# Three low-weight subtractions of the opening move from VectorE to GpSimd

**Profile.** The page is one execution under the profiler, slowest core; times in us unless marked ns, Lnnn a source line. Parts: engine busy times, 40 slices in busy tenths (PEclk is TensorE's granted clock), DMA queues, the critical chain, the costliest instruction groups (busy, mean ns, idle before and its releaser), DMA issues.

```text
span 1236.8 us, 25760 instructions
## 1 busy us (share of the span) xinstructions
PE 1218.0 (98%) x9364; PEld 1132.1 (92%) x9364; DVE 895.2 (72%) x1671; ACT 692.4 (56%) x1271; POOL 179.9 (15%) x215
## 2 busy tenths in 40 slices
PE   9999999999999989999999999999999999999997
PEld 7899999999999889999989999888889979888887
DVE  7697688878546869888756667977555797877553
ACT  7666356555434656555545555777444586777442
POOL 1433150000112333000010004100011105000010
PEclk9999999999999999999999999999999999999999
DMA  8223258766553346556654454666656523665662
GB/s 293 79 87 121 86 172 228 208 194 201 186 156 120 103 121 207 184 185 195 215 168 138 136 154 135 204 185 184 187 184 197 188 86 116 196 185 183 195 191 74
DMA packets 60546, 205.00 MB, mean 166 GB/s; under 512 B 6145, under 2 KB 14769, under 8 KB 60465
## 3 DMA queue, kind: packets, MB, share of 16 engines
q1 hardware_dynamic: 56144, 199.51, 52.1%
q10 hardware_dynamic: 4320, 4.38, 1.1%
HBM read 199.67 MB, written 4.19 MB: 165 GB/s over the span
## 4 chain that ended last, share of the span: by engine, by line
PE 89%; DVE 7%; ACT 3%; issue 1%; POOL 0%; DVEq 0%; ACTq 0%
PE bank L334 27%; PE bank L330 21%; PE bank L332 16%; PE bank L333 16%; DVE cb L708 2%; DVE w_lo L279 1%; PE bank L1694 1%; PE bank L1707 1%; ACT sm_s L1774 1%; PE bank L1717 1%; ACT w_hi L270 1%; DVE sm_d L1732 0%; ACT sm_d L1774 0%; PE bank L1508 0%; PE bank L2600 0%
## 5 line engine op out<-in xcount | busy, mean ns | idle before, releaser
L279 DVE TENSOR_TENSOR w_lo<-raw,w_hi 128x1024 fp32r<-128x1024 f32 (+1 forms) x356 | 459.3, 1292 | 161.6 <-ACT w_hi L270 160.8
L270 ACT ACTIVATE w_hi<-raw 128x1024 fp32r<-128x1024 f32 (+1 forms) x356 | 384.9, 1084 | 205.3 <-PE bank L334 198.4
L334 PE MATMUL bank<-x,w_lo 128*128 128x256 f32 (+2 forms) x1752 | 496.0, 283 | 0.0
L332 PE MATMUL bank<-x,w_hi 128*128 128x272 f32 (+2 forms) x1240 | 357.1, 288 | 0.0
L333 PE MATMUL bank<-x,w_hi 128*128 128x272 f32 (+2 forms) x1240 | 352.4, 284 | 0.0
L334 PEld LDWEIGHTS bank<-x,w_lo 128*128 128x128 f32 x1752 | 328.8, 188 | 0.1
L332 PEld LDWEIGHTS bank<-x,w_hi 128*128 128x128 f32 x1240 | 233.2, 188 | 2.2 <-DVE w_lo L279 0.6
L333 PEld LDWEIGHTS bank<-x,w_hi 128*128 128x128 f32 x1240 | 233.1, 188 | 0.4
L330 PE MATMUL bank<-x,w_hi 128*128 128x512 f32 x512 | 181.5, 397 | 0.0
L330 PE MATMUL bank<-m,w_hi 128*128 128x512 f32 x448 | 155.4, 390 | 0.0
L334 PE MATMUL bank<-m,w_lo 128*128 128x256 f32 x512 | 144.2, 282 | 0.0
(11 more groups left out here) (361 smaller groups left out, 1810.2 us busy)
## 6 DMA issues: line engine op xcount, KB each, us to landing
raw<-w_up SPq DMA_DIRECT2D x88, 512.0 KB, 4.1
raw<-w_mlp_up SPq DMA_DIRECT2D x64, 512.0 KB, 4.2
raw<-w_mlp_down SPq DMA_DIRECT2D x64, 512.0 KB, 4.1
raw<-w_down SPq DMA_DIRECT2D x32, 704.0 KB, 4.1
raw<-w_mix_in SPq DMA_DIRECT2D x28, 512.0 KB, 4.1
raw<-w_moba_in SPq DMA_DIRECT2D x24, 512.0 KB, 4.0
raw<-w_swa_in SPq DMA_DIRECT2D x12, 512.0 KB, 3.6
raw<-w_mix_out SPq DMA_DIRECT2D x8, 512.0 KB, 3.5
```

Of the source, the lines that this page charges most:

```text
L270: nc.scalar.activation(w_hi[:, slot, 0:WIDTHS[g]], raw[:, slot, 0:WIDTHS[g]], ACT.Copy).then_inc(hi_ready, 1)
L279: nc.vector.tensor_tensor(w_lo[:, slot, 0:WIDTHS[g]], raw[:, slot, 0:WIDTHS[g]], w_hi[:, slot, 0:WIDTHS[g]].bitcast(F32), ALU.subtract).th ...
L332: nc.tensor.matmul(out, whi, xh, start=(chunk == 0), stop=False)
L334: mm = nc.tensor.matmul(out, wlo, xh, start=False, stop=end)
```

**Timings so far.**

| | us |
|---|---|
| median of three runs | 1239.96 |
| lowest, highest | 1238.63, 1240.32 |
| the profiled execution, its own time | 1238.6 |
| its span in the profile | 1236.8 |

**Task.**

```python
def even_mixer(h, w_in, conv_a_w, dn_conv_w, a_log, dt_bias, dn_norm_w, w_out):
    p = h @ w_in
    a_gate_in, a_gate_out, a_h, qkv, z, beta_raw, alpha_raw = jnp.split(p, splits, -1)
    y_a = a_gate_out * causal_dwconv(a_gate_in * a_h, conv_a_w)
    qkv = jax.nn.silu(causal_dwconv(qkv, dn_conv_w))
    q, k, v = jnp.split(qkv, 3, -1)
    ...
    q = l2_norm(q) * (DN_HEAD_DIM ** -0.5)
    k = l2_norm(k)
    ...
    o = rms_norm(gated_delta_rule(q, k, v, beta, g), dn_norm_w) * jax.nn.silu(z)
    return jnp.concatenate([y_a, y_b], -1) @ w_out
```

**Modification.** Three of the subtractions of the opening, those of pieces 6, 7 and 8 (the seventh to the ninth), leave VectorE's order: the calls `rest(3)`, `rest(4)` and `rest(5)`. GpSimd makes them in a new function, `pool_rest`, with the same operands: two before its first square and one behind it. As the counter `lo_ready` runs in order, GpSimd waits for piece 5's low part, which VectorE makes, and VectorE waits for piece 8's low part, which GpSimd makes, before it does piece 9's.

```diff
+        def pool_rest(pool, g):
+
+            slot = g % RING
+            pool.wait_ge(hi_ready, g + 1)
+            pool.wait_ge(lo_ready, g)
+            nc.gpsimd.tensor_tensor(w_lo[:, slot, 0:WIDTHS[g]], raw[:, slot, 0:WIDTHS[g]],
+                                    w_hi[:, slot, 0:WIDTHS[g]].bitcast(F32), ALU.subtract).then_inc(lo_ready, 1)
...
             evict_conv(0)
             evict_z(0)
-            rest(3)
             conv(0, between=1)
-            rest(4)
             evict_z(1)
             conv(1, between=2)
-            rest(5)
             conv(2)
             evict_conv(3)
+            dve.wait_ge(lo_ready, lin.piece0 + 6 + AHEAD)
             rest(6)
             conv(3)
             rest(7)
...
-            for u in range(4):
+            pool_rest(pool, 3 + AHEAD)
+            pool_rest(pool, 4 + AHEAD)
+            squares(0)
+            pool_rest(pool, 5 + AHEAD)
+            for u in range(1, 4):
                 squares(u)
```

**Estimate beforehand.** TensorE, busy 98% of the span, was taken as the bound. 3.40 us saved against about 7 us of blocking and late taps gave 3.9 us of delay: 1239.96 + 3.9 = 1243.9 us, range 1240.0 to 1247.0.

**Effect.** Run time stayed within half a per cent, up by 0.41%.

The changed kernel took 1245.47 us in the median of 13 runs (1241.35 to 1247.47), the kernel before 1239.96 us beside it. The ratio is 1.0041 with an interval of 1.0033 to 1.0048: slower by 0.41%, or some 5 us, and clear of noise. The profiled execution is one of 1245.47 us; its span is 1243.7 us, against 1236.8 before.

A forecast was written before the change was run, and what follows sets the result against it.

The forecast's parts named there:

- The place: Before the sums of squares, TensorE waits 0.9 us on `relv`; VectorE's gain up to that, and any loss, reaches TensorE.
- GpSimd's price: Each moved 128x1024 subtraction takes GpSimd 2.40 us, from a 128x1088 product's 2.55; it holds the engine about 2.33.
- The exclusion: GpSimd and VectorE instructions with two SBUF operands shut each other out until done; each move blocks taps up to 2.33 us.
- The sum: Up to `relv`: 3.40 us saved, about 7 us of blocking and late taps paid; middle taken, 3.9 us late.
- The dead heat: Piece 7 and VectorE's second tap ask together: tap first, `relv` 3.4 to 3.5 us late; GpSimd first, 4.4 us.
- signs of being right: GpSimd subtractions about 2.4 us; taps over 2 us; `relv` at 39.5 to 41; wait 4 to 5 us; later times shifted.
- The new wait and the queues: VectorE's wait for piece 8 costs nothing; tiles 6 to 8 don't wait, and loads land ahead of ScalarE's roundings.
- What becomes of the delay: After the sums of squares, the whole 3.9 us delay counts to the end: 1243.9 us; chance 0.58.
- the third rival: TensorE, behind its hole, runs 4.9 us at half rate; 2.5 us added, 1246.4; chance 0.14.
- Without exclusion: Opening: the engines don't exclude each other, `relv` at 35.65, 0.8 us saved, 1239.2; chance 0.08.
- given back later: TensorE's later delta-rule waits shrink or taps slip better: up to 1.5 us less or more, about 1241.5; chance 0.16.
- GpSimd's 4 us a piece: GpSimd takes 4 us for each moved piece: 3.9 + 5, or 1248.9; chance 0.04.

The follow-up runs named there:

- the clearings: Changed kernel with each GpSimd subtraction replaced by three clearings of the same buffer, some 2.4 us, reading nothing; median 1240.02 us beside 1239.27 of before.
- kernel with a hole made by VectorE: Kernel before, with VectorE's subtraction of piece 10 made three times and GpSimd as before; median 1244.43 us beside 1239.98, ratio 1.0040.
- the filled kernel: Changed kernel with 26 idle TensorE products in the hole ahead of the sums of squares; median 1242.82 us beside 1239.98 of before, then 1242.74 beside 1238.89.
- piece 6 alone: Changed kernel with only piece 6 left on GpSimd, pieces 7 and 8 back on VectorE; median 1241.00 us beside 1239.27 of before, ratio 1.0012.

**Why the prediction was right and where it was off.**

**The place.** Right. TensorE's wait on `relv` grew from 0.9 to 3.4 us, and no other appeared; the later waits on `expb` and on line 842 (834 before) are 0.5 and 1.0 us as in the earlier trace rows.

**GpSimd's price.** Right: 2.40 us from the 128x1088 product; measured 2.40, 2.68 with a tap in front, and 2.40.

**The exclusion.** Right, and shown by the clearings, which are as long and shut nothing out. One clause is too wide: that a VectorE instruction with one SBUF input is free. Line 878 reads one tensor, of 4x272, and a column of scalars, and takes 0.73 us beside GpSimd's last square (37.20 to 38.29). In the kernel with a hole made by VectorE, where that square is over before, the same instruction takes 0.34:

```profile
38.02 0.34 DVE L876 TENSOR_SCALAR g<-braw,prm 4x272 f32<-4x272 f32 x1
```

The sum isn't touched by this, as the instruction took 0.73 us before the change too. The dead heat at 24.3 us went to VectorE: its second tap, the eviction at 24.74, then 2.27 us for the last tap.

**The sum.** The sign was right and the size too large. For the order that came about, 3.4 to 3.5 us of delay was worked out for `relv`; it came to 2.56. The term at fault is "about 7 us of blocking and of late taps": with 3.40 us saved, 2.56 us of delay means about 6.0. The first convolution agrees (27.52 forecast, 27.3 to 27.4 measured). Then piece 8 began at 28.86 and not at 29.32: it was forecast behind a tap, but fell beside the eviction of tile 4, which nothing shuts out. From there the taps ran 0.5 to 0.9 us ahead of the forecast: the third convolution over at about 33.3 (34.00), `relv` at 38.91 (39.85). The forecast then took the middle with the other order and 3.9 us, another 0.45 too much. So three of its signs of being right were missed: `relv` at 39.5 to 41 (38.91), a wait of 4 to 5 us (3.4), and a tap of over 2 us in each of the first three convolutions (the third has none; the four taps of 4.11 us are the last of the second convolution, which stood still, and the three of the third).

**The new wait and the queues.** Right: VectorE subtracts piece 9 directly behind the eviction, at 33.58; the tiles and loads wait for nothing new.

**What becomes of the delay.** Here the forecast's likeliest case fell short. It counted the delay through to the end, and it does go through. But the third rival, that TensorE comes out of its hole slowly, came true on top of it and had been given 0.14. In the profiled execution it cost 2.66 us of work at half rate, 2.5 us being the rival's price. That price was taken from the opening's products of 661 ns, where the granted clock of before reads 1.00, so no row of before showed it, and its closeness is in part luck. A fourth sign, the same times from there on, only shifted, was missed with it. By medians the change cost 5.5 us, by least runs 2.7; the difference is the clock's. So 1243.9 was nearer to the 1245.47 than its working deserves, and that is luck: the wait was put 1.3 us too high and the clock left out, two errors that partly cancel. The Trainium skill, page "TensorE: Matmul & The Clock Gate", Part 1, has the rule that an idle TensorE falls to 1.2 GHz and that activity releases it; the changed kernel agrees with it (0.50 behind the hole), the profile of the same hole made by VectorE shows an execution where it didn't come to that, and the fall near 131 us, with TensorE busy, goes against it: there the measurement decides.

**The other rivals.** Without exclusion 0.8 us was promised; the clearings won 0.2 to 0.3, as ScalarE held VectorE up three times. Part of the gap is a wrong sum: piece 10's high part at 33.65, then 1.13, 0.66, 0.04 and 0.43 us end `relv` at 35.9 and not at 35.65, which leaves 0.5 us to win. Nothing was given back later: at 158 us the same small wait comes 6.8 us late. GpSimd's 4 us a piece didn't come.

What stays open is the second fall, between 123 and 134 us. It shows in nine of the twelve profiles, of kernels with GpSimd's pieces and without. The three that lack it, that of before among them, are of executions at a mean clock of 0.998. Other runs of the kernel before lose clock too: seven of the 13 are at 0.997, and of the 77 beside the experiments 12 lie at 1242.2 to 1243.6 us (0.994 to 0.996). No profile shows where; how far the change makes the second fall more frequent can't be told from mean clocks.

**What to carry to other kernels.**

Work that moves from VectorE to GpSimd isn't gone from VectorE while both read two operands from SBUF: ask what VectorE does beside it, and price the move at up to GpSimd's time, not at nothing (here 2.56 us lost where 3.40 us of VectorE's work was saved). VectorE's evictions out of PSUM, and GpSimd's instructions that only write, ran beside the other engine unslowed. A longer hole in TensorE cost its added length here and then, in most executions, about as much again in clock. The runs suggest, though their intervals don't prove it, that such a hole is better filled with part of the work behind it, with the rest of that work left between the sums and the small products. Where runs of a kernel lie in steps, compare least runs for the schedule and medians for what a user gets.

**What the runs showed of the hardware that was not expected.**

TensorE's clock also fell where it wasn't idle at all: in the filled kernel, at 128 to 130 us, it was busy for 2.00 of 2.00 us and read 0.50. There and in the changed kernel the fall came at the end of sixteen small products of the delta rule (16x16 and 64x64), at 129.9 us, or 0.4 us behind them, at 127.6; the profile of before has the same sixteen from 123.06 to 124.73 us and no fall. A hole of 3.4 us left the clock at 1.00 in one execution and not in two others, and one of 2.4 us (piece 6 alone) halved it too. The runs of the unchanged kernel lie in steps too (six and seven of 13, 1.5 us apart), so most of the spread between runs of these kernels goes with the mean granted clock, 0.998 in the least and 0.993 to 0.994 in the highest of the changed kernel and of the one with a hole made by VectorE. A GpSimd instruction also shut out a VectorE instruction that reads one tensor, on 4 partitions: 0.73 us in place of 0.34. And a GpSimd clearing of 128x1024 beside VectorE's taps slowed neither: 0.95 us, as alone, and 1.04 for two taps.
